# Order of the projection and the gates given out beside the third mixer of a hybrid decoder

**Trace summary.** The page is one execution under the profiler, slowest core; times in us unless marked ns, Lnnn a source line. Parts: engine busy times, 40 slices in busy tenths (PEclk is TensorE's granted clock), DMA queues, the critical chain, the costliest instruction groups (busy, mean ns, idle before and its releaser), DMA issues. The chain is left out here.

```text
span 2817.4 us, 45798 instructions
## 1 busy us (share of the span) xinstructions
PE 2343.8 (83%) x19764; PEld 2153.5 (76%) x19764; DVE 1106.9 (39%) x1527; ACT 733.3 (26%) x907; POOL 832.1 (30%) x598
## 2 busy tenths in 40 slices
PE   4878787778889979999958778776878998999996
PEld 1866676567777979999928667665767788899996
DVE  1172575546343542221121644644644445322212
ACT  2342320231122232221124323113212133322211
POOL 1321220123132434444413212101412234344442
PEclk8978896788899989999969889887978999999998
DMA  5432121111123323222253211210202233232231
GB/s 195 135 106 69 49 70 49 46 41 43 63 92 99 110 68 90 90 91 90 68 193 108 101 65 56 70 61 28 61 31 84 90 99 106 75 91 91 84 97 62
DMA packets 68037, 233.45 MB, mean 83 GB/s; under 512 B 10736, under 2 KB 11248, under 8 KB 67312
## 3 DMA queue, kind: packets, MB, share of 16 engines
q1 hardware_dynamic: 60912, 214.88, 23.9%
q10 hardware_dynamic: 6912, 15.53, 1.6%
HBM read 219.03 MB, written 11.35 MB: 82 GB/s over the span
## 5 line engine op out<-in xcount | busy, mean ns | idle before, releaser
L605 POOL TENSOR_TENSOR ring_lo<-ring,w_hi 128x512 fp32r<-128x512 f32 x552 | 767.4, 1411 | 1512.8 <-ACT w_hi L1170 1446.1
L646 PE MATMUL gm<-H_hi,ring_lo 128*128 128x260 f32 x3456 | 754.0, 301 | 132.3 <-ACT GT L1414 34.7
L646 PE MATMUL gm<-H_hi,w_hi 128*128 128x260 f32 x3456 | 727.3, 293 | 0.9 <-ACT arena L1195 0.9
L646 PE MATMUL gm<-H_lo,w_hi 128*128 128x260 f32 x3456 | 724.2, 292 | 0.0
L646 PEld LDWEIGHTS gm<-H_hi,ring_lo 128*128 128x128 f32 x3456 | 567.3, 199 | 176.6 <-issue 116.2
L646 PEld LDWEIGHTS gm<-H_hi,w_hi 128*128 128x128 f32 x3456 | 558.9, 197 | 4.0 <-issue 2.0
L646 PEld LDWEIGHTS gm<-H_lo,w_hi 128*128 128x128 f32 x3456 | 559.8, 198 | 0.5 <-issue 0.5
L1170 ACT ACTIVATE w_hi<-ring 128x1024 fp32r<-128x1024 f32 x272 | 287.1, 1056 | 479.1 <-PE gm L646 214.6
L1107 PE MATMUL gm<-AF_hi,ring_lo 128*128 128x260 f32 x704 | 142.9, 284 | 6.4 <-DVE AF_lo L2095 6.4
L595 POOL TENSOR_TENSOR X<-X,GT 128x520 f32<-128x520 f32 x32 | 49.8, 1555 | 322.5 <-DVE GT L2075 322.5
L1107 PE MATMUL gm<-AF_hi,w_hi 128*128 128x260 f32 x704 | 142.2, 283 | 0.0
(11 more groups left out here) (396 smaller groups left out, 2686.3 us busy)
## 6 DMA issues: line engine op xcount, KB each, us to landing
ring<-wall SPq DMA_DIRECT2D x372, 512.0 KB, 3.6
WB<-wbranch SPq DMA_DIRECT2D x32, 256.0 KB, 3.7
xsave<-X SPq DMA_DIRECT2D x2, 2080.0 KB, 10.4
X<-xsave ACTq DMA_DIRECT2D x8, 520.0 KB, 5.2
arena<-states ACTq DMA_DIRECT2D x8, 512.0 KB, 3.5
sst<-arena ACTq DMA_DIRECT2D x8, 512.0 KB, 3.7
X<-xt SPq DMA_DIRECT2D x1, 2080.0 KB, 7.7
y<-H SPq DMA_DIRECT2D x1, 2080.0 KB, 6.3
```

The lines of the kernel that those rows point to most:

```text
L605: pool.tensor_tensor(ring_lo[:, SLOT[i], k], ring[:, SLOT[i], k], hi[:, k].bitcast(F32), ALU.subtract).then_inc(parts_ready, 1)
L646: ins = pe.matmul(out[:, hf, 0:HALF], w[a][:, k, :], src[b][:, k, HALF * hf:HALF * (hf + 1)], start=first and a == "lo", stop=last and a == b)
```

**Old kernel.**

| what | value |
|---|---|
| time, median of 3 runs | 2802.61 us (2799.86 to 2806.51) |
| the profiled execution's own time | 2819.19 us |
| its span in the trace | 2817.4 us |
| mean granted TensorE clock (of full speed) | 0.891 |
| PE (TensorE matmul) busy | 2343.8 us, 83% |
| DVE (VectorE) busy | 1106.9 us, 39% |
| ACT (ScalarE) busy | 733.3 us, 26% |
| POOL (GpSimd) busy | 832.1 us, 30% |

**Reference program.**

```python
proj = h @ p['w_in']
# columns of proj: RWKV-7 | retention | gated delta | HGRN2 | gates (4 x 1024)
...
gates = jax.nn.sigmoid(proj[..., OFF_GATE:])
for n, y_b in enumerate((y_rw, y_ret, y_gdn, y_hg)):
    term = gates[..., n * D_MODEL:(n + 1) * D_MODEL] * (y_b @ p['w_branch'][n])
    merged = term if merged is None else merged + term
out = merged @ p['w_out']
...
x = x + g1 * mix                 # then norm, SwiGLU FFN, second residual
```

**Patch.** The order of the tasks beside GD.

`project(RT)` gives the eight projection tiles of the fourth mixer, `gates(RW)` the eight gate tiles of the second. Their number, and the stages after which a task is due, stay the same; no modulation tiles are given out beside GD. The weights' layout in memory follows the plan, and so does the order of their loads.

```diff
-    beside = {HG: project(RW), RW: project(GD) + gates(HG), GD: gates(RW) + project(RT), RT: gates(GD)}
+    beside = {HG: project(RW), RW: project(GD) + gates(HG), GD: project(RT) + gates(RW), RT: gates(GD)}
```

**After the run.** The kernel now needs 0.85% more time.

The changed kernel takes 2832.05 us (median of 4 runs, 2828.39 to 2839.29) beside 2804.56 us for the kernel before (4 runs). The ratio on record is 1.0085, 95% interval 1.0053 to 1.0117, about 24 us or 12 us a layer; the two medians lie 27.5 us apart. The changed kernel is slower by 0.85 to 1%. The forecast was 2797 us.

A forecast was written before the change was run, and what follows sets the result against it. It took TensorE's order of mixer products and large tasks as the bound: 15 to 20 us gained early against 13 to 17 us lost late, some 3 us a layer, 6 us for both, so 2797 us; range 2770 to 2822 us.

The forecast's parts named there:

- The early stages end 15 to 20 us sooner: Third mixer up to and with the diagonal inverse: fewer sigmoid waits, VectorE multiplications and TensorE work save 15 to 20 us.
- its way to the other side: Early stages bound by the mixer's own chain: only about 7 us a layer return, near 2819 us; slower: chance 0.35.
- The 13.7 us of extra TensorE time lie nearly all in the open late, because TensorE has little slack: Late stages: eight gates' 13.7 us beyond eight projections is nearly all exposed; part of a 13 to 17 us loss.
- VectorE takes each gate, about 2 us more at the end: Late stages: VectorE must take each gate before going on, about 2 us more before the third mixer's output is written.
- Work ahead is one gate instead of two projections: Late stages: TensorE can work ahead by one gate, not two projections; no size of its own within 13 to 17 us.
- The sum: Early gain against late loss: a balance of some 3 us a layer saved, 6 us for both, so 2797 us.

**Why the prediction was wrong.**

The forecast was 2797 us, within 2770 to 2822 us; the kernel took 2832 us, with a ratio of 1.0085 to the time before. In what follows the early part of the third mixer goes up to and with the diagonal inverse, and the late part from there to the load of the fourth mixer's states; times are per layer.

Main cause: what the gates bring to the late part lies in the open there, and what leaves the early part comes back only in part. The early part became 12.1 us shorter, though TensorE was busy 17.2 us less in it; the other 5.0 us became idle time. The late part became 20.8 us longer: TensorE was busy 13.9 us longer in it and idle 6.9 us longer (32.0 us for 25.0 us). The end of the second mixer took 5.1 us more. Taking the multiplication of these gates away from VectorE brought the late idle time down to 23.8 us. Taking out three of four matmuls of their second product did not bring the busy time back as time, and why the rest of the late loss stays with both taken out is open in part.

- **The early stages end 15 to 20 us sooner: direction right, size too large.** They got from 105.7 to 93.6 us. TensorE's freed time turned into waits for the mixer's operands, 11.7 us at the transposes and 9.7 us before the first scores. That the mixer's own chain sets the pace here is shown by a run in which the projections were kept out of the end of the second mixer: TensorE was busy 6.9 us longer in the early part, which took 92.8 us all the same. The prediction had this as its way to the other side; it took place, though 12 us came back and not 7.
- **The 13.7 us of extra TensorE time lie nearly all in the open late, because TensorE has little slack: size met, reason failed.** TensorE was busy 13.9 us longer in the late part. But it idled 25.0 of 118.0 us there even before the change, and with three of four of the gates' branch matmuls left out the late part lost 2.1 us only; the kernel took 1.0080 times as long as the kernel before (1.0085 with them). TensorE's idle time rose from 32.0 to 36.2 us, in part because the next gate's first product needs the PSUM buffer that ScalarE's sigmoid empties (that wait rose from 4.6 to 8.1 us), and its granted clock fell from 0.83 to 0.81 and 0.78.
- **VectorE takes each gate, about 2 us more at the end: this term was mis-sized.** Leaving its multiplication out shortened the late part by 6.8 us and took the added idle time away (23.8 us for 32.0 us). About 3 us of the late loss were block copies that had come to stand beside GpSimd's add. But the multiplication had cost 5.1 us early as well, so little of the difference between the orders is VectorE's; and with it left out ScalarE has to free the second product's buffer, so a part of the wait is moved and not gone.
- **Work ahead is one gate instead of two projections: named, but given no time.** With both parts left out in both orders, the late part is still 15.0 us longer with the gates in it (131.5 us beside 116.5 us), and the kernels are 0.7 to 1.0% apart. This is not waiting: TensorE idles 27.6 us beside 27.1 us and is busy 14.4 us longer, at a granted clock of 0.78 beside 0.85. By an estimate from busy time and clock, about 5 us of it are more work and the rest goes with the lower clock. In these two kernels 16.6 us passed between two of the mixer's products at its end where 8.7 us do with projections; 2.84 us of that is a wait for ScalarE's sigmoid, and a pair of the tiles' matmuls took 0.64 us instead of 0.40 us. No run held the clock, and none took away the second buffer, the sigmoid or the GpSimd add alone, so why this order runs at the lower clock, and what a wait has to do with it, is not shown.
- **The end of the second mixer was not in the sum.** Projections need not wait for that mixer, so TensorE slips them in between its last products: 71.9 us instead of 66.8 us. With this forbidden the stretch took 66.6 us, but the late part grew by 3.0 us, and the whole time, 1.0067, could not be told from the change's.
- **The sum.** -12.1 + 20.8 + 5.1 gives 13.7 us a layer where the forecast had -3 us. These stretches are of two profiled executions whose spans differ by 20.1 us, and not by the 27.5 us of the sum for both layers, so a few us a layer are chance. TensorE's busy time in the whole span is the same before and after (2343.8 and 2343.5 us).

**What to carry to other kernels.**

When tasks are reordered beside a latency chain, price a task by what it holds (buffers, another engine's turn) and by what the chain lets pass, and not by its arithmetic alone: here 17.2 us of TensorE's time taken out of stages that the mixer's own chain paces brought 12.1 us, and three quarters of a gate's second product taken out brought next to nothing. Look for the pace of the stretch that is to get shorter before crediting it. When moving tasks out of stages that then idle, let more tasks fall due there: ten instead of eight took the wait at the scores from 10.5 to 1.7 us and most of the loss with it (ratio to the kernel before 1.0027). And when work is taken out of an engine as a test, read its idle time and its granted clock in that stretch beside the time: both can take up what was saved.

**What the runs showed of the hardware.**

VectorE's 32x256 fp32 copies took 0.28 us alone and 1.24 to 1.36 us while GpSimd ran a tensor add or subtraction, about as long as one GpSimd instruction (1.29 to 1.38 us); moved by one stage they took 0.28 us again. The Trainium skill, "SBUF — State Buffer", section "Who interferes with whom", says that such copies can run in a mode that needs the port pair shared with GpSimd, and that the one that comes second is blocked for the whole instruction; the trace agrees, with these numbers.

In the changed kernel TensorE's granted clock stood at 0.50 of full speed, the lower of its levels (1.2 of 2.4 GHz), from 659 us on, after a stretch without matmuls. Its trace in windows of 6 us (PE busy, then granted clock, DMA share, GB/s):

```profile
653.00:659.00 6.00, 0.00 (x0) 0.61 0.00 0
659.00:665.00 6.00, 3.79 (x32) 0.50 0.01 3
665.00:671.00 6.00, 2.13 (x80) 0.50 0.00 0
671.00:677.00 6.00, 3.52 (x31) 0.50 0.01 3
677.00:683.00 6.00, 6.00 (x35) 0.61 0.00 0
```

So the first inverse and a part of the next gate's matmuls ran at the lower level, the latter at 0.64 us a pair where a pair at the higher level took 0.40 us. In the kernel before, the four windows of the same length from 666 to 690 us, around and behind its first scores, had 0.69, 0.74, 0.54 and 0.50, and over the whole late part the mean is 0.83 in both kernels: the clock does not tell the change apart. It does tell kernels apart whose gates were cut: with most of the second product and VectorE's multiplication left out it was 0.85 with the gates early and 0.78 with the gates late.
